# Moving ScalarE's exponentials and the upper half of the turned mix ahead of the copy of the turned weights, in the short heads of a hybrid attention and expert layer

## The chip, the cores and the metric

The kernel runs on one NeuronCore of one Trainium2 chip. The metric is the device time of one execution in microseconds (us), the median of several runs; lower is better. TensorE is written PE, VectorE DVE, ScalarE ACT, GpSimd POOL and SyncE SP, as in the profile. All engines run their own instruction queues in program order and wait for one another through semaphores only.

## What is computed

One layer over 1024 positions of width 1024. The part that matters here is the differential attention, its output norm, and the output projection that follows:

```python
# q, k: 4 heads x 2 maps x 64; v: 4 heads x 128; causal, blocks of 128 queries
s = einsum(q_block, k)                      # two maps per head
p = softmax(where(mask, s, NEG_INF))
a = p[map 0] - lam * p[map 1]
att = rms_norm(a @ v, diff_out_norm_g) * (1 - lambda_init)
sg  = rms_norm(su * (w_s @ layer_norm(sv) + b))      # spatial gating groups
h   = x + concat(att, sg) @ w_out
...
out = h + hier_moe(rms_norm(h))             # 32 experts, two per token
```

Ahead of it stands the input projection, behind it a router and the experts, which take more than half of the time.

## The kernel before

The program is written by hand, engine by engine, with one block of Python for each. After the input projection come 32 *heads*: `UNITS` lists them, query blocks t = 7, 6, ..., 0 with four heads each, so head u has query block 7 - u // 4 and looks at 128 x (t + 1) keys. Heads 16 to 31 (t from 3 down to 0) are the *short heads*: both score maps fit in one PSUM tile (`one_bank`).

A short head u goes through the engines in this way.

- PE: `both_scores(u)` writes both maps into PSUM. It takes the slot that head u - 2 used, so it waits (`slot_free`) for both exponentials of head u - 2. PE issues it two heads ahead: PE's step u begins with the scores of head u + 2.
- DVE: `maxima(u)` takes the row maxima of both maps (L1214). DVE does this two heads ahead too.
- ACT: `exponentials(u, 0)` and `exponentials(u, 1)` (L817, one map each, with the row sum; each gives two rows in the profile, an ACTIVATE and a read of its accumulator).
- DVE: `combine(u)`: the reciprocals of the sums (L1220), the factor of the second map (L1221) and the weighted difference of the maps (L1223), in `prob_small`.
- PE: `turn_weights(u)` transposes the difference into PSUM (L1514 from `prob_small`).
- ACT: `turned_out(u, 0)` copies it to SBUF (`probT_small`, L748). This is the copy of the turned weights.
- PE: `values(u)` multiplies it with v (L1651); PE issues it one head late, behind the turning of head u + 1.
- DVE: `head_out(u)` scales the result into `att` (L1230). `values(u + 1)` waits for it.

Between these steps lies the output projection of the query blocks that are already done. From head 19 on (`FIRST_OUT`) PE does a quarter of one block's projection per head: `early_out(t, j)`, j = 0 to 3, 12 matmuls of 128x512 (L1656 to L1658, where t counts blocks in the order in which they were done). Its input is the normalised mix of attention and gating, turned by PE in two parts (`turn_part`, L1514 from `att` and from `su`) and split by ACT into an upper half (`upper_part`, L748 into `mix_hi`) and by DVE into the remainder (`lower_part`, L1237 into `mix_lo`). `part_turned(u)` says in which heads: 17 and 18 for the first block, then 20 and 21, 24 and 25, 28 and 29. The turning of the second part waits on PE until the remainder of the first part is out, because both go through the same PSUM bank.

ACT also squares the mix for its norm (`sum_squares`, L839, four squares of 128x128) in the heads listed in `norm_at`, after which POOL normalises it (L558, L559, L628, L630 or L632), and it copies the output weights to an upper half (`upper_out_weights`, L748 into `wo_hi`) in heads 4 to 17, from which POOL subtracts (`lower_out_weights`, L617). DVE adds the projection's result to the residual (`residual`, L1065) in heads 20, 22, 24 and so on; the next quarter that starts a new half waits for it.

In the loop over heads, ACT's order is what the change touches.

Of the kernel before, what the change touches and what calls it, by code (L numbers as in the profile page):

```python
# [37 lines left out]
T = SEQ // P  # L38
KD = D // P
H = 4  # L40
# [28 lines left out]
TWO_MAPS = 16  # L69
# [13 lines left out]
def build(nc, x, positions, norm_mix_g, w_in, q_norm_g, k_norm_g, lambda_q1, lambda_k1, lambda_q2,  # L83
# [4 lines left out]
    with ctx:  # L88
# [178 lines left out]
        def bank(i):  # L267
            return PS[i // 2][:, BANK * (i % 2):BANK * (i % 2) + BANK]
# [115 lines left out]
        def done_groups(u):  # L384

            return sum(UNITS[w][0] // 4 + 1 for w in range(u + 1))
# [39 lines left out]
        def score_tile(u, m, n):  # L426

            start = BANK * m if one_bank(u) else 0
            return PS[score_slot(u, m)][:, start:start + n]

        def prob_of(u, m):

            return prob_small[(u - BIG) % PROBS][:, m, :] if one_bank(u) else prob[:, u % PROBS, m, :]

        def probT_of(u):

            return probT_small[:, u % 2] if one_bank(u) else probT[:, u % 2]

        def mix_buffer(t):

            return 0 if t % 2 == 0 else 1 if t < EARLY_OUT else 2

        def out_step(u):

            return divmod(u - FIRST_OUT, 4)

        def part_turned(u):

            if u in (FIRST_OUT - 2, FIRST_OUT - 1):
                return 0, u - FIRST_OUT + 2  # L450
            t, j = out_step(u)
            if u >= FIRST_OUT and j in (1, 2) and t + 1 < EARLY_OUT:
                return t + 1, j - 1
            return None
# [6 lines left out]
        def _(sp):  # L461
# [53 lines left out]
            def load_more(o, _):  # L515
                weights = sp.value_load(eidi[0:1, 1, bass.ds(o, 1)], min_val=0, max_val=NE - 1)
                sp.wait_ge(dn_used, DN * (o + NE))
                load_gate_up(o + NE, weights)
                load_down(o + NE, weights)
# [11 lines left out]
        def _(pool):  # L531
# [199 lines left out]
            def more(o, _):  # L731

                send_rows(o + NE, 1, y_more)
                pool.wait_ge(rows_turned, o + NE + 2)
                fetch_rows(o + NE + 2, 1, rows_more, idx1_set, o + NE + 1)
                pool.wait_ge(rows_more, 16 * o + 32)
                pool.wait_ge(y_more, 16 * o + 16)
# [5 lines left out]
        def _(act):  # L743
# [3 lines left out]
            def copy(dst, src):  # L747
                return nc.scalar.activation(dst, src, ACT.Copy)  # L748
# [63 lines left out]
            def exponentials(u, m):  # L812
                n = UNITS[u][0] + 1
                act.wait_ge(max_done, 2 * u + m + 1)
                if u >= PROBS:
                    act.wait_ge(a_turned, done_groups(u - PROBS))
                nc.scalar.activation(prob_of(u, m)[:, 0:P * n], score_tile(u, m, P * n), ACT.Exp,  # L817
                                     bias=nmax[:, 2 * u + m:2 * u + m + 1],
                                     accum_out=lsum[:, u, m:m + 1]).then_inc(exp_done, 1)

            def turned_out(u, group):

                w = min(4, UNITS[u][0] + 1 - 4 * group)
                act.wait_ge(a_turned, done_groups(u - 1) + group + 1)
                if u >= 2:
                    act.wait_ge(o_ready, u - 1)
                copy(probT_of(u)[:, 4 * group:4 * group + w, :],
                     bank(6)[:, 0:P * w].rearrange("p (k n) -> p k n", n=P)).then_inc(aT_done, 1)

            def sum_squares(i):  # L830

                m, t = normed[i]
                if m is su:
                    act.wait_ge(sg_gated, 2 * G if t >= T // 2 else G)
                else:
                    act.wait_ge(o_done, UNITS.index((t, H - 1)) + 1)
                act.wait_ge(inv_done, max(2 * T, 2 * T + i - 1))
                for g in range(H):
                    nc.scalar.activation(sq[:, i % 2, P * g:P * g + P], m[:, t, P * g:P * g + P], ACT.Square,  # L839
                                         accum_out=sums[:, i % 2, g:g + 1]).then_inc(sums_done, 1)  # L840

            def upper_part(t, part):

                if t == 0:
                    act.wait_ge(o_ready, BIG)
                act.wait_ge(half_turned, 2 * t + part + 1)
                copy(mix_hi[mix_buffer(t)][:, 4 * part:4 * part + 4, :], bank(5).rearrange("p (k n) -> p k n", n=P))\
                    .then_inc(half_hi_done, 1)

            def upper_mixed(t):  # L850

                act.wait_ge(mix_turned, t - EARLY_OUT + 1)
                copy(mix_hi[mix_buffer(t)][:, :, :], PS[0][:, :].rearrange("p (k n) -> p k n", n=P))\
                    .then_inc(mix_hi_done, 1)

            def upper_out_weights(kk):

                act.wait_ge(wo_in, 16)
                if kk < 4:
                    act.wait_ge(s_ready, 2 * H * (kk + 1))  # L860
                elif kk < 7:
                    act.wait_ge(a_turned, done_groups(BIG - 2 if kk == 4 else BIG - 1))
                else:
                    act.wait_ge(o_ready, BIG)
                copy(wo_hi[kk][:, :], wo_raw[:, kk, :]).then_inc(wo_hi_done, 1)
# [4 lines left out]
            for u in range(H * T):  # L870
                if TWO_MAPS <= u + 1 < H * T:
                    exponentials(u + 1, 0)
                if u + 1 < TWO_MAPS:
                    exponentials(u + 1, 1)
                turned_out(u, 0)
                if TWO_MAPS <= u + 1 < H * T:
                    exponentials(u + 1, 1)
                if u + 2 < TWO_MAPS:
                    exponentials(u + 2, 0)
                if UNITS[u][0] >= 4:  # L880
                    turned_out(u, 1)
                for kk in out_weights_at.get(u, ()):
                    upper_out_weights(kk)
                if u in norm_at:
                    sum_squares(list(norm_at).index(u))
                if part_turned(u):
                    upper_part(*part_turned(u))
            upper_mixed(EARLY_OUT)
            sum_squares(2 * T - 1)

# [159 lines left out]
        def _(dve):  # L1050
# [439 lines left out]
            def more(o, _):  # L1490
                product_out(o + NE)
                turn_rows(o + NE + 1)
                split_down(o + NE)
                hid_out(o + NE)
                split_another(o + 1)
# [429 lines left out]
```

## Time and profile before

| | us |
|---|---|
| median of 3 runs | 1159.67 |
| lowest and highest | 1156.40, 1160.37 |
| the profiled execution | 1159.18 |
| its span in the profile | 1157.0 |

The profile's span runs from the first to the last instruction of that execution; 2.2 us lie around it. All times inside the trace are counted from the start of the span. PE is busy for 91% of it. The short heads lie between about 325 and 415 us.

### The profile page before, as it was taken

How to read it: one execution, taken by the hardware profiler on the slowest of the kernel's cores; microseconds unless marked ns; L12 is line 12 of the kernel's file. 1: busy time of each engine (PE TensorE's matmuls, PEld its weight loads, DVE VectorE, ACT ScalarE, POOL GpSimd, SP SyncE). 2: the span in 40 equal slices, each digit the busy share in tenths (PEclk: the TensorE clock that was granted, in tenths of full speed). 3: DMA queues.
4: the chain of work that ended last, by engine and by line, in shares of the span. 5: the costliest groups of instructions: out<-in, count | busy, mean ns of one | idle time of the engine just before them, and what ended most of it. 6: DMA issues, size and time to landing. Idle time of an engine off the chain costs nothing.

```text
span 1157.0 us, 15241 instructions
## 1 busy us (share of the span) xinstructions
PE 1056.2 (91%) x5363; PEld 870.2 (75%) x5365; DVE 822.0 (71%) x791; ACT 672.6 (58%) x805; POOL 351.6 (30%) x448
## 2 busy tenths in 40 slices
PE   7999999989878999928999999999999999999950
PEld 6888888857757778816888888888888888888840
DVE  4322146689974443397789889899898889998936
ACT  3533133067874432234678777887787778787820
POOL 0258039940774441011122221221212212222110
PEclk9999999999999999959999999999999999999985
DMA  8312110031010101155999999999999999999929
GB/s 286 93 47 55 46 46 10 1 146 38 19 38 20 37 19 56 71 227 208 352 386 379 385 394 380 398 399 390 400 394 386 387 378 386 371 362 382 352 106 397
DMA packets 68507, 266.86 MB, mean 231 GB/s; under 512 B 17136, under 2 KB 17776, under 8 KB 51568
## 3 DMA queue, kind: packets, MB, share of 16 engines
q1 hardware_dynamic: 56480, 245.30, 55.5%
q0 software_dynamic: 9792, 16.80, 3.9%
q10 hardware_dynamic: 2192, 4.20, 0.9%
q8 instruction: 25, 0.41, 0.1%
q14 instruction: 18, 0.15, 0.0%
HBM read 259.44 MB, written 25.69 MB: 246 GB/s over the span
## 4 chain that ended last, share of the span: by engine, by line
PE 80%; DVE 8%; POOL 4%; ACT 3%; DMA 2%; issue 2%; POOLq 0%; SPq 0%; ACTq 0%; DVEq 0%
PE ps L1656 13%; PE ps L1658 13%; PE ps L1657 13%; PE ps L1838 10%; PE ps L1514 6%; PE ps L1844 5%; PE ps L1524 5%; PE ps L1526 5%; PE ps L1525 5%; PE ps L1632 2%; PE ps L1651 2%; POOL rp L597 1%; POOL inv L559 1%; PE ps L1765 1%; DVE prob L1223 1%
## 5 line engine op out<-in xcount | busy, mean ns | idle before, releaser
L748 ACT ACTIVATE ew_hi<-ew_raw 128x2048 fp32r<-128x2048 f32 x198 | 374.7, 1915 | 83.0 <-DMA ew_raw<-in_expert_w_up 51.0
L1422 DVE TENSOR_TENSOR ew_lo<-ew_raw,ew_hi 128x2048 fp32r<-128x2048 f32 x132 | 297.2, 2289 | 40.8 <-ACT ew_hi L748 39.8
L1656 PE MATMUL ps<-ew_hi,xT_hi 128*128 128x512 f32 x528 | 209.7, 397 | 2.6 <-DVE xT_lo L1440 1.5
L1658 PE MATMUL ps<-ew_hi,xT_lo 128*128 128x512 f32 x528 | 206.5, 391 | 0.0
L1657 PE MATMUL ps<-ew_lo,xT_hi 128*128 128x512 f32 x528 | 206.1, 390 | 0.0
L1430 DVE TENSOR_TENSOR ew_lo<-ew_raw,ew_hi 128x2048 fp32r<-128x2048 f32 x66 | 149.4, 2289 | 12.7 <-ACT ew_hi L748 12.5
L681 POOL COPY idx<-slots 128x1 int32 (+1 forms) x33 | 39.5, 1198 | 289.4 <-ACT y L748 289.4
L1524 PE MATMUL ps<-w_hi,hn_lo 128*128 128x512 f32 x320 | 125.9, 393 | 1.0 <-DVE hn_lo L1078 1.0
L1525 PE MATMUL ps<-w_lo,hn_hi 128*128 128x512 f32 x320 | 125.1, 391 | 0.0
L1526 PE MATMUL ps<-w_hi,hn_hi 128*128 128x512 f32 x320 | 125.0, 391 | 0.0
L1084 DVE SCALAR_TENSOR_TENSOR w_lo<-w_raw,gmix,w_hi 128x512 fp32r<-128x512 f32 x40 | 32.2, 806 | 123.6 <-ACT w_hi L760 123.6
L1656 PEld LDWEIGHTS ps<-ew_hi,xT_hi 128*128 128x128 f32 x528 | 99.5, 189 | 22.8 <-DVE xT_lo L1440 1.8
L1658 PEld LDWEIGHTS ps<-ew_hi,xT_lo 128*128 128x128 f32 x528 | 99.5, 188 | 21.5
L1657 PEld LDWEIGHTS ps<-ew_lo,xT_hi 128*128 128x128 f32 x528 | 99.7, 189 | 20.0
L1838 PE MATMUL ps<-ew_hi,actT_hi 128*128 128x512 f32 x264 | 106.1, 402 | 1.3 <-ACT y L748 1.3
L1838 PE MATMUL ps<-ew_lo,actT_hi 128*128 128x512 f32 x264 | 103.3, 391 | 0.0
L760 ACT ACTIVATE w_hi<-w_raw,gmix 128x512 fp32r<-128x512 f32 x40 | 28.8, 722 | 124.5 <-PE ps L1526 124.5
L1524 PEld LDWEIGHTS ps<-w_hi,hn_lo 128*128 128x128 f32 x320 | 60.5, 189 | 13.6 <-DVE hn_lo L1078 1.4
L748 ACT ACTIVATE xT_hi<-ps 128x1024 fp32r<-128x1024 f32 (+1 forms) x35 | 35.0, 1002 | 60.8 <-PE ps L1514 60.8
L1526 PEld LDWEIGHTS ps<-w_hi,hn_hi 128*128 128x128 f32 x320 | 60.4, 189 | 12.8
L1525 PEld LDWEIGHTS ps<-w_lo,hn_hi 128*128 128x128 f32 x320 | 60.5, 189 | 12.5
L1844 PE MATMUL ps<-ew_hi,actT_lo 128*128 128x512 f32 x264 | 65.3, 389 | 0.0
(254 smaller groups left out, 1779.0 us busy)
## 6 DMA issues: line engine op xcount, KB each, us to landing
ew_raw<-in_expert_w_gate SPq DMA_DIRECT2D x66, 1024.0 KB, 7.8
ew_raw<-in_expert_w_up SPq DMA_DIRECT2D x66, 1024.0 KB, 9.0
ew_raw<-in_expert_w_down SPq DMA_DIRECT2D x66, 1024.0 KB, 7.1
w_raw<-in_w_in SPq DMA_DIRECT2D x40, 256.0 KB, 2.7
yin<-expert_rows SPq DMA_DIRECT2D x8, 1024.0 KB, 12.2
xin<-in_x SPq DMA_DIRECT2D x8, 512.0 KB, 8.1
wo_raw<-in_w_out SPq DMA_DIRECT2D x1, 4096.0 KB, 14.1
h<-in_x SPq DMA_DIRECT2D x8, 512.0 KB, 3.3
```

Source lines behind the costliest of these rows:

```text
L748: return nc.scalar.activation(dst, src, ACT.Copy)
L1422: dve.tensor_tensor(ew_lo[:, c, :], ew_raw[:, c, :], ew_hi[:, c, :].bitcast(F32), ALU.subtract)\
L1430: dve.tensor_tensor(ew_lo[:, slot, :], ew_raw[:, slot, :], ew_hi[:, slot, :].bitcast(F32), ALU.subtract).then_inc(dn_lo_done, 1)
L1514: ins = pe.transpose(dst[:, P * b:P * b + P], src[:, P * b:P * b + P], ident[:, :])
L1524: pe.matmul(bank(t), hn_lo[:, kk, rows], w, start=(kk == 0), stop=False)
L1525: pe.matmul(bank(t), hn_hi[:, kk, rows], w_lo[:, s % RING, :], start=False, stop=False)
L1526: return pe.matmul(bank(t), hn_hi[:, kk, rows], w, start=False, stop=(kk == KD - 1))
L1656: pe.matmul(dst, hi, w_hi, start=first, stop=False)
L1657: pe.matmul(dst, hi, w_lo, start=False, stop=False)
L1658: return pe.matmul(dst, lo, w_hi, start=False, stop=last)
L1838: pe.matmul(bank(6 + b), actT_hi[:, kk, :], by_row(w, GU + kk // 2, down_slot(i, kk // 2))[:, kk % 2, cols], start=(kk == 0 and w is ew_hi ...
L1844: ins = pe.matmul(bank(6 + b), actT_lo[:, kk, :], by_row(ew_hi, GU + kk // 2, down_slot(i, kk // 2))[:, kk % 2, BANK * b:BANK * b + BANK], ...
```

## The change

In the step of head u (15 to 30) ACT does the second exponential of head u + 1 right behind the first one, and the upper half of the turned mix right behind that, where a head has one. The copy of the turned weights of head u follows, and what came between it and these two steps stays in its order behind it. The other engines' programs are the same. One line of the file is gone, so lines behind it are numbered one lower after the change.

```diff
             for u in range(H * T):
                 if TWO_MAPS <= u + 1 < H * T:
                     exponentials(u + 1, 0)
+                    exponentials(u + 1, 1)
                 if u + 1 < TWO_MAPS:
                     exponentials(u + 1, 1)
+                if part_turned(u):
+                    upper_part(*part_turned(u))
                 turned_out(u, 0)
-                if TWO_MAPS <= u + 1 < H * T:
-                    exponentials(u + 1, 1)
                 if u + 2 < TWO_MAPS:
                     exponentials(u + 2, 0)
                 if UNITS[u][0] >= 4:
...
                 if u in norm_at:
                     sum_squares(list(norm_at).index(u))
-                if part_turned(u):
-                    upper_part(*part_turned(u))
```

ACT's queue in heads 17 and 18 before: `prob_small2` is head 18, `prob_small0` head 19, `probT_small` the turned weights of heads 17 and 18, `mix_hi0` the two parts of the first block's mix.

```order
L817 ACTIVATE prob_small2_113,lsum_87<-ps1,nmax_86 128x512
L748 ACTIVATE probT_small_114<-ps3 128x512
L817 ACTIVATE prob_small2_113,lsum_87<-ps1,nmax_86 128x512
L748 ACTIVATE wo_hi7_134<-wo_raw_125 128x1024
L748 ACTIVATE mix_hi0_116<-ps2 128x512
L817 ACTIVATE prob_small0_111,lsum_87<-ps0,nmax_86 128x512
L748 ACTIVATE probT_small_114<-ps3 128x512
L817 ACTIVATE prob_small0_111,lsum_87<-ps0,nmax_86 128x512
L839 ACTIVATE sq_84,sums_82<-su_106 128x128 x4
L748 ACTIVATE mix_hi0_116<-ps2 128x512
```

The same two heads on ACT with the change:

```order
L817 ACTIVATE prob_small2_113,lsum_87<-ps1,nmax_86 128x512 x2
L748 ACTIVATE mix_hi0_116<-ps2 128x512
L748 ACTIVATE probT_small_114<-ps3 128x512
L748 ACTIVATE wo_hi7_134<-wo_raw_125 128x1024
L817 ACTIVATE prob_small0_111,lsum_87<-ps0,nmax_86 128x512 x2
L748 ACTIVATE mix_hi0_116<-ps2 128x512
L748 ACTIVATE probT_small_114<-ps3 128x512
L839 ACTIVATE sq_84,sums_82<-su_106 128x128 x4
```

The second exponential stands directly behind the first, and each part of `mix_hi0` has moved from behind the copy of the weights and the work that follows it to the place ahead of that copy.

ACT's queue in heads 20 and 21 before, the second block's mix (`mix_hi1`), with the exponentials of heads 21 (`prob_small2`) and 22 (`prob_small0`):

```order
L817 ACTIVATE prob_small2_113,lsum_87<-ps0,nmax_86 128x384
L748 ACTIVATE probT_small_114<-ps3 128x384
L817 ACTIVATE prob_small2_113,lsum_87<-ps0,nmax_86 128x384
L839 ACTIVATE sq_84,sums_82<-su_106 128x128 x4
L748 ACTIVATE mix_hi1_117<-ps2 128x512
L817 ACTIVATE prob_small0_111,lsum_87<-ps1,nmax_86 128x384
L748 ACTIVATE probT_small_114<-ps3 128x384
L817 ACTIVATE prob_small0_111,lsum_87<-ps1,nmax_86 128x384
L748 ACTIVATE mix_hi1_117<-ps2 128x512
```

And with the change:

```order
L817 ACTIVATE prob_small2_113,lsum_87<-ps0,nmax_86 128x384 x2
L748 ACTIVATE mix_hi1_117<-ps2 128x512
L748 ACTIVATE probT_small_114<-ps3 128x384
L839 ACTIVATE sq_84,sums_82<-su_106 128x128 x4
L817 ACTIVATE prob_small0_111,lsum_87<-ps1,nmax_86 128x384 x2
L748 ACTIVATE mix_hi1_117<-ps2 128x512
L748 ACTIVATE probT_small_114<-ps3 128x384
```

Here the squares of the norm, which stood ahead of the first part of `mix_hi1`, now stand behind it and behind the copy.

## Rows read from the trace of the kernel before

**Rows 1.** Who waited for whom on PE, 320 to 415 us: total, times, longest.

```profile
PE ps L1514 <- DVE mix_lo L1237: 2.8, 4, 1.4
PE ps L1632 <- ACT prob_small L817: 2.8, 8, 0.5
PE ps L1651 <- DVE att L1230: 2.8, 5, 1.2
PE ps L1514 <- DVE prob_small L1223: 1.9, 2, 1.5
PE ps L1656 <- DVE h L1065: 0.5, 1, 0.5
```

**Rows 2.** Timeline, PE, head 23: start, length, what [idle before <- releaser].

```profile
368.95 0.83 PE L1651 MATMUL ps<-v,probT_small 128*128 128x128 f32 x6
370.26 0.39 PE L1632 MATMUL ps<-qk_hi,qk_lo 64*128 64x256 f32 x2 [0.47 <-ACT prob_small L817]
```

**Rows 3.** Timeline, ACT, the same stretch and the next copy.

```profile
369.15 0.49 ACT L748 ACTIVATE probT_small<-ps 128x384 f32<-128x384 f32 x1 [3.03 <-PE ps L1514]
369.54 0.57 ACT L817 ACTIVATE prob_small<-ps,nmax 128x384 f32<-128x384 f32 x1
...
371.27 0.46 ACT L817 ACTIVATE prob_small<-ps,nmax 128x256 f32<-128x256 f32 x1
...
374.29 0.49 ACT L748 ACTIVATE probT_small<-ps 128x384 f32<-128x384 f32 x1 [2.46 <-PE ps L1514]
```

**Rows 4.** Timeline, heads 20 and 21, the mix on ACT, DVE and PE.

```profile
352.81 0.60 PE L1514 MATMUL ps<-ident,att 128*128 128x128 f32 x4
358.64 0.58 ACT L748 ACTIVATE mix_hi<-ps 128x512 fp32r<-128x512 f32 x1
359.25 0.69 DVE L1237 TENSOR_TENSOR mix_lo<-ps,mix_hi 128x512 fp32r<-128x512 f32 x1 [4.96 <-ACT mix_hi L748]
360.00 0.66 PE L1514 MATMUL ps<-ident,su 128*128 128x128 f32 x4 [1.35 <-DVE mix_lo L1237]
```

**Rows 5.** Timeline, heads 17 and 18, DVE, POOL and PE.

```profile
333.34 7.09 POOL L617 TENSOR_TENSOR wo_lo<-wo_raw,wo_hi 128x1024 fp32r<-128x1024 f32 x3 [1.24 <-ACT wo_hi L748]
339.10 0.66 PE L1514 MATMUL ps<-ident,su 128*128 128x128 f32 x4 [0.66 <-DVE mix_lo L1237]
339.15 1.29 DVE L1221 SCALAR_TENSOR_TENSOR mixc<-lsum,lam,linv 128x1 f32<-128x1 f32 x1
340.48 0.75 DVE L1223 SCALAR_TENSOR_TENSOR prob_small<-prob_small,mixc 128x512 f32<-128x512 f32 x1
341.28 0.66 PE L1514 MATMUL ps<-ident,prob_small 128*128 128x128 f32 x4 [1.53 <-DVE prob_small L1223]
```

**Rows 6.** Timeline, head 21, POOL and DVE side by side.

```profile
360.19 1.04 POOL L628 TENSOR_TENSOR su<-su,inv 128x512 f32<-128x512 f32 x1
360.65 0.60 DVE L1221 SCALAR_TENSOR_TENSOR mixc<-lsum,lam,linv 128x1 f32<-128x1 f32 x1
361.28 1.74 DVE L1223 SCALAR_TENSOR_TENSOR prob_small<-prob_small,mixc 128x384 f32<-128x384 f32 x1
361.31 1.30 POOL L630 TENSOR_TENSOR su<-su,gsgu 128x512 f32<-128x512 f32 x1
```

**Rows 7.** Timeline, PE: waits of heads 21 and 26.

```profile
364.20 0.94 PE L1651 MATMUL ps<-v,probT_small 128*128 128x128 f32 x6 [0.22 <-DVE att L1230]
390.38 0.44 PE L1514 MATMUL ps<-ident,prob_small 128*128 128x128 f32 x2 [0.35 <-DVE prob_small L1223]
390.97 0.71 PE L1651 MATMUL ps<-v,probT_small 128*128 128x128 f32 x4 [0.15 <-DVE att L1230]
```

**Rows 8.** Windows: PE, PEld, DVE, ACT, POOL busy us (x instructions), granted clock, DMA share, GB/s.

```profile
342.00:343.00 1.00, 0.59 (x3) 0.59 (x4) 0.35 (x2) 1.00 (x2) 0.00 (x0) 0.55 0.07 16
...
348.00:349.00 1.00, 1.00 (x4) 0.72 (x4) 0.57 (x2) 0.00 (x0) 0.58 (x1) 0.54 0.00 0
349.00:350.00 1.00, 1.00 (x6) 0.82 (x5) 0.00 (x0) 0.00 (x0) 0.00 (x0) 1.00 0.00 0
```

## The prediction

> **What bounds the kernel now.** I read the waits of PE over the short heads first, then the timelines of PE, ACT, DVE and POOL side by side there, then the granted clock. PE is busy for 91% of the span, so what can be gained is the time in which it stands still. The waits view lists that for the short heads by cause [rows 1]: 2.8 us in eight waits of the score matmuls for an exponential, 2.8 in four waits of the second part of the mix for the remainder of the first, 2.8 in five waits of `values` for DVE's scaled heads, 1.9 in two waits of the turning for the combined maps, and 0.5 for the residual. The two largest that ACT's order makes are the first two.
>
> The first is seen in head 23 [rows 2]: PE has done `values` at 369.78 and starts the next scores at 370.26, after 0.47 us of waiting. ACT shows why [rows 3]: the first exponential of head 24 was done before, but the second stands behind the copy of the turned weights, which starts at 369.15 after 3.03 us of idleness and only when PE has turned them. It runs from 369.54 on, and its slot in PSUM is free only then. The second is seen in heads 20 and 21 [rows 4]: PE turns the attention part at 352.81, ACT copies it at 358.64, almost six microseconds later and after the copy of head 20's weights, the second exponential and the squares, DVE's remainder runs at 359.25, and PE, which wanted to turn the other part, gets it at 360.00 after 1.35 us. Everywhere else in these heads ACT has idle time of 2.5 to 3 us ahead of each copy [rows 3], so the moved instructions fit into time that is idle now.
>
> **The scores' waits.** Nothing is added or dropped; sixteen exponentials and eight copies change places. The second exponential of head u + 1 needs only its maximum, which DVE takes ahead of the difference of head u, and PE cannot turn head u before that difference. So it runs in the idle time ahead of the copy. Between two copies, 369.15 and 374.29, lie 5.14 us [rows 3]. ACT needs 0.39 of it for the copy (to 369.54), 1.73 for one exponential and the four squares of a norm (369.54 to 371.27), 0.5 for the other exponential and, in some heads, 0.6 for an upper half [rows 4]: some 3.2 us. The exponentials end about 2 us ahead of the copy, and the scores come after that copy's turning: no wait is left. The eight waits give 2.8 us. If I am wrong on the slack, the lower bound is zero here; 2.8 is the upper one.
>
> The first moved exponential, in head 15, has the least room, since the heads there follow faster. If it does not fit, the price is its own length, once: 0.57 us at 384 columns [rows 3], a little more at its 512. I take zero.
>
> **The mix.** With the change the upper half is copied as soon as PE has turned the part. In head 20 that is at about 353.4 (352.81 + 0.60), 0.5 on ACT and 0.69 on DVE bring the remainder to about 355, and PE wants the second part three microseconds later: the wait of 1.35 goes, as do the like ones of heads 25 and 29, which with it make 2.8 less the 0.66 of head 18, so 2.1 us [rows 1, 5]. The new order makes the copy of the weights wait behind the upper half, and so for PE's turning of the part. That turning stands ahead of the turning of the weights on PE's own queue, and from head 20 on twelve matmuls lie between the two, so nothing queues up. In heads 17 and 18 there are none between; the upper half then has the 0.6 us in which PE turns the weights, and takes 0.5. The price, if it is late, is at most 0.5 us in each of two heads. I take zero.
>
> **Heads 17 and 18, where less comes.** Head 18 has the longest waits: 0.66 us for the remainder and 1.53 for the difference [rows 5]. With the change the upper half comes about 2 us earlier: it no longer stands behind the copy of the weights and the second exponential (0.49 and 0.57 in rows 3) and a copy of output weights twice as wide. So the remainder, which let PE go on at 339.10, is out by about 337, and the 0.66 goes. But the difference of head 18 gains little by it. Its factor (L1221) is a tiny operation that took 1.29 us and ended at 340.44, where POOL's three subtractions end (333.34 + 7.09 = 340.43); the next, L1223, took its plain 0.75 with POOL idle [rows 5]. Head 21 shows what happens if POOL has a further operation waiting [rows 6]: L1221 is held until POOL's L628 ends at 361.23, then L1223 is held through L630, taking 1.74. With the change L1221 would come at about 337, be held to the end of the second subtraction (about 338.1), and L1223 would be held through the third, to end 0.5 us behind it, near 341.0. That is 341.23 before, so 0.2 to 0.3 us come of it, and PE's 0.66 and 1.53 us become one wait of about 2.1. The other bound is that DVE gets in twice between the subtractions: then L1223 ends near 339.1 and 2.1 us are gained. Rows 6 are the very pattern (L1221 let in, L1223 arriving just after, POOL's next one in flight), so I take 0.3.
>
> The Trainium skill, "SBUF — State Buffer", "Who interferes with whom", has a rule that speaks against a gain here: a DVE instruction with two SBUF inputs contends with a POOL instruction that reads SBUF, and whichever issues first keeps the shared ports for the whole instruction. The third subtraction would be issued before L1223, so by the rule the term is 0.3 and the sum below stays; if DVE were served in between, it would be 2.1. Rows 6 agree with the rule.
>
> **The waits that follow from these.** Head 21's `values` wait of 0.22 and head 26's 0.35 and 0.15 [rows 7] come from differences that start late, behind a late remainder, and are then held by POOL. With the remainder three microseconds earlier they go: 0.7 us. The wait for the residual, 0.5 us once [rows 1], stays: it is in head 31, where no scores lie between the end of a quarter and the start of the next, and the heads with scores cover it (the first pair of score matmuls alone takes 0.39 [rows 2], and two more pairs and the masks follow). What stays too are the first three waits of the 2.8 us for DVE's scaled heads (heads 16 to 18), which hang on the maxima, not on ACT.
>
> **The sum.** 2.8 + 2.1 + 0.3 + 0.7 = 5.9 us. Behind the short heads PE stays on the path into the expert stage, and what follows starts from PE's results, so it moves up by as much. The profiled execution took 1159.18 us, of which the span is 1157.0: 1159.18 - 5.9 = 1153.3. The median of the runs is 0.5 above that execution, within their spread of 4 us; I say 1153.4.
>
> **What the clock adds.** The granted clock falls from 2.4 to 1.2 GHz soon after head 18's stall, at about 342.1 (0.55 in that microsecond), and is back at about 348.9 [rows 8]. PE is busy throughout, so the 6.8 us at half clock cost about 3.4. With the change the stall of head 18 is about as long, one wait in place of two. So I leave the fall where it is. Should it stay away, 3.4 us more are gained.
>
> **The rivals.**
>
> The clock does not fall: 5.9 + 3.4 = 9.3, 1149.9 us. For it: the stall may be near the edge, since the wait of 1.2 us for a scaled head a few microseconds earlier did not bring it down [rows 1]. Against it: the difference of head 18 still has to wait for POOL. If DVE is also served between the subtractions, another 1.8 come off: 1148.1. Together 0.2.
>
> The waits come back under another name: PE's scores no longer wait, but the next quarter then waits for the residual, whose cover was partly the wait that is gone. The residual wait is 0.5 us without scores in between [rows 1]; if it takes the place of the eight score waits, only 3.1 of the 5.9 are left: 1156.1. Against it: only one step in four starts with such a wait. 0.13.
>
> It ends slower: the differences now start earlier, while POOL is normalising, and are held there as in head 21, where L1221 and L1223 together took 2.3 us, some 1.5 more than free [rows 6]. There are nine normalisations in the short heads. This decides from where the difference comes later than PE can turn it: the hold has to use up the twelve matmuls that PE does in between and the turning (from 360.66 to 363.98, 3.3 us in head 21 [rows 4, 7]) and then cost more than 1 us in each of nine heads, so that 5.9 are eaten and 3.5 more. Full holds with no cover would give 9 x 1.5 - 5.9 = 7.6 us, 1166.8. Against it: a difference is needed only a head after it can start. 0.04.
>
> The forecast itself gets 0.63.
>
> **How the numbers follow.** About 0.3%, 3.5 us, is what a measurement of this kernel can tell from no change. The forecast and the clock's case are beyond it, and the case of waits under another name lies at 3.1, just within; leaving some of the forecast's own spread to that side, faster gets 0.80, the same 0.15, slower 0.05. The likeliest case has 1152 to 1155 for its own. The range reaches down to the clock's case, 1148.5, and up to the renamed waits with half a microsecond of spread and a little more, 1157.0.
>
> **What would show it.** In the profile after: no score matmul waits for an exponential from head 20 on; the second part of the mix never waits for the remainder there; ACT's idle time ahead of the copies is shorter by the second exponential; L1223 of head 18 still ends about half a microsecond behind POOL's third subtraction; the window of low clock is there, a little earlier. Wrong it would be if the scores wait for the residual or for DVE instead, if L1223 of head 18 ends near 339, or if the clock stays up.

## The result, and the profile after

The changed kernel takes 1149.69 us (median of 5 runs, 1147.46 to 1149.81); the kernel before, over 5 runs, 1157.26. The ratio is 0.9917, 95% interval 0.9901 to 0.9933: 0.83% faster, 9.6 us with 7.8 to 11.5 for an interval. The two medians, which rest on five runs each, are 7.6 us apart, the spans of the two profiled executions 9.7. The time lies in the forecast range, but by the ratio the gain is 1.6 times the 5.9 us of the sum: the waits that were forecast went, and their price was wrong. The profiled execution took 1149.37 us.

```profile
span 1147.3 us, 15242 instructions
```

Who waited for whom on PE, 315 to 405 us, after (before: [rows 1]; lines are one lower now):

```profile
PE ps L1650 <- DVE att L1229: 2.4, 3, 1.2
PE ps L1513 <- DVE prob_small L1222: 1.8, 1, 1.8
PE ps L1513 <- ACT probT L748: 1.8, 2, 1.0
PE ps L1513 <- DVE prob L1222: 1.4, 3, 0.6
PE ps L1655 <- DVE h L1064: 0.5, 1, 0.5
```

The waits for `probT` and `prob` belong to the heads ahead of 16 and are the same before (1.8 and 1.4 us from 315 us on). The eight waits for an exponential and the four for the remainder of the mix are gone, and with them the two 0.2 us waits for scaled heads and the 0.4 one for a difference. What is left of DVE's scaled heads are the three waits of heads 16 to 18, as forecast. Head 23 on PE (before: [rows 2]) goes from `values` to the scores without a pause:

```profile
366.40 0.83 PE L1650 MATMUL ps<-v,probT_small 128*128 128x128 f32 x6
367.16 0.39 PE L1631 MATMUL ps<-qk_hi,qk_lo 64*128 64x256 f32 x2
```

Heads 20 and 21 on ACT, DVE and PE (before: [rows 4]):

```profile
352.92 0.61 PE L1513 MATMUL ps<-ident,att 128*128 128x128 f32 x4
352.94 0.56 ACT L817 ACTIVATE prob_small<-ps,nmax 128x384 f32<-128x384 f32 x1
353.50 0.57 ACT L817 ACTIVATE prob_small<-ps,nmax 128x384 f32<-128x384 f32 x1
354.05 0.59 ACT L748 ACTIVATE mix_hi<-ps 128x512 fp32r<-128x512 f32 x1
354.67 0.69 DVE L1236 TENSOR_TENSOR mix_lo<-ps,mix_hi 128x512 fp32r<-128x512 f32 x1 [0.27 <-ACT mix_hi L748]
356.63 0.49 ACT L748 ACTIVATE probT_small<-ps 128x384 f32<-128x384 f32 x1 [1.99 <-PE ps L1513]
358.26 0.61 PE L1513 MATMUL ps<-ident,su 128*128 128x128 f32 x4
```

The two exponentials and the upper half end 2 us ahead of the copy, and the remainder (to 355.36) 2.9 us ahead of the second turning. Head 18 (before: [rows 5]):

```profile
335.18 7.47 POOL L617 TENSOR_TENSOR wo_lo<-wo_raw,wo_hi 128x1024 fp32r<-128x1024 f32 x3 [0.60 <-ACT wo_hi L748]
339.52 0.83 DVE L1220 SCALAR_TENSOR_TENSOR mixc<-lsum,lam,linv 128x1 f32<-128x1 f32 x1
340.39 2.81 DVE L1222 SCALAR_TENSOR_TENSOR prob_small<-prob_small,mixc 128x512 f32<-128x512 f32 x1
340.80 0.61 PE L1513 MATMUL ps<-ident,su 128*128 128x128 f32 x4
343.25 0.66 PE L1513 MATMUL ps<-ident,prob_small 128*128 128x128 f32 x4 [1.84 <-DVE prob_small L1222]
```

The factor L1220 is let in between two of POOL's subtractions, and the difference L1222 is held through the third: it ends at 343.20, 0.55 us behind POOL's 342.65. PE's two waits have become one of 1.84. The granted clock (before: [rows 8]) falls behind it as before, but for 3.4 us in place of 6.8:

```profile
344.00:345.00 1.00, 0.62 (x3) 0.62 (x4) 0.99 (x4) 1.00 (x5) 0.00 (x0) 0.72 0.07 16
345.00:346.00 1.00, 1.00 (x6) 1.00 (x6) 0.94 (x2) 1.00 (x7) 0.21 (x1) 0.50 0.00 0
...
347.00:348.00 1.00, 1.00 (x9) 0.56 (x6) 0.00 (x0) 0.00 (x0) 0.92 (x2) 0.58 0.00 0
348.00:349.00 1.00, 1.00 (x5) 0.82 (x5) 0.90 (x2) 0.00 (x0) 0.92 (x2) 1.00 0.00 0
```

**Where the time came from.** PE turns the weights once per head, so the interval from one such row of PE's timeline to the next is the length of a head, with no pricing of waits in it. These are the turnings of heads 19 and 31, before and then after:

```profile
350.11 0.60 PE L1514 MATMUL ps<-ident,prob_small 128*128 128x128 f32 x4
412.82 0.27 PE L1514 MATMUL ps<-ident,prob_small 128*128 128x128 f32 x1
```

```profile
350.64 0.60 PE L1513 MATMUL ps<-ident,prob_small 128*128 128x128 f32 x4
404.88 0.27 PE L1513 MATMUL ps<-ident,prob_small 128*128 128x128 f32 x1
```

In us:

| from turning head to turning head | before | after | difference |
|---|---|---|---|
| 16 to 18 | 10.87 | 10.33 | 0.54 |
| 18 to 19 | 8.83 | 7.39 | 1.44 |
| 19 to 31 | 62.71 | 54.24 | 8.47 |

These are 10.45 us. In the profiled executions 2.5 us were lost ahead of head 15, where nothing was changed. Some 1.1 of them are lost by 242 us already, and the other 1.4 come where the later execution was at 1.2 GHz for 3.4 us near 246 us and the earlier one was not (before, then after):

```profile
246.00:247.00 1.00, 1.00 (x4) 0.43 (x3) 0.96 (x2) 0.89 (x1) 0.60 (x2) 1.00 1.00 414
```

```profile
246.00:247.00 1.00, 1.00 (x6) 1.00 (x6) 1.00 (x2) 0.00 (x0) 0.99 (x4) 0.50 1.03 422
```

Behind the heads 1.8 us were gained. So the spans differ by 9.7. The clock's 1.4 us in the short heads (the row from 18 to 19) and the 1.4 near 246 us cancel in them; 9.0 of the 10.45 us are the other two rows.

### The profile page after: what moved, and what is told of

The parts are those of the page before. It is cut to its first block, busy times and chain, and to the rows that moved or that the text cites. A ratio compares the mean times of both kernels' runs of the same rounds, so it can differ in the third digit from the quotient of the medians.

```text
span 1147.3 us, 15242 instructions
## 1 busy us (share of the span) xinstructions
PE 1053.7 (92%) x5364; PEld 871.0 (76%) x5365; DVE 822.0 (72%) x791; ACT 672.8 (59%) x805; POOL 357.7 (31%) x448
## 4 chain that ended last, share of the span: by engine, by line
PE 82%; DVE 8%; POOL 4%; ACT 3%; DMA 2%; issue 1%; POOLq 0%; SPq 0%; ACTq 0%; DVEq 0%
PE ps L1655 13%; PE ps L1657 13%; PE ps L1656 13%; PE ps L1837 11%; PE ps L1513 6%; PE ps L1843 5%; PE ps L1523 5%; PE ps L1525 5%; PE ps L1524 5%; PE ps L1650 2%; PE ps L1631 2%; POOL rp L597 2%; POOL inv L559 1%; PE ps L1764 1%; DVE prob L1222 1%
```

## The experiments

The theory after the result (A): the waits that went are the forecast ones, and each cost more than the idle time that the waits view lists for it on PE's matmul row. The rival (B): they cost what is listed, and the rest is the clock. Two runs take the halves of the change apart, four change what stands around head 18's stall, two repeat profiles, two seek a better kernel. Their ratios are to runs of the kernel before on the same chip.

**The second exponential alone.**

```diff
                     exponentials(u + 1, 0)
+                    exponentials(u + 1, 1)
...
                 turned_out(u, 0)
-                if TWO_MAPS <= u + 1 < H * T:
-                    exponentials(u + 1, 1)
```

> Only the second exponential is moved; the upper half of the mix stays behind the copy and the squares. Theory A (a wait on PE costs more than the idle time listed for it, because the work around it no longer overlaps; about 0.1 us more for a wait of the scores, 0.4 to 0.5 more for a wait of the mix): the eight waits of the scores for an exponential go, 2.8 us listed and about 3.5 by the intervals between turnings; of the mix waits some 1.6 us listed stay, since the upper half comes only half a microsecond earlier. 4 to 5 us faster than before. Theory B (a wait costs what is listed, and what came on top in the changed kernel was the clock): 3.5 us by the intervals, and the rest only where the low clock is shorter.

Measured: 1154.07 us, ratio 0.9963 (0.9948 to 0.9977), 4.3 us.

**The upper half of the mix alone.**

```diff
+                if part_turned(u):
+                    upper_part(*part_turned(u))
                 turned_out(u, 0)
...
-                if part_turned(u):
-                    upper_part(*part_turned(u))
```

> Only the upper half of the mix is moved; the second exponential stays behind the copy. Theory A: the mix waits of heads 21, 25 and 29 go, 2.2 us listed, and the intervals that hold them shrink by 2.2 plus three times 0.4 to 0.5; the scores still wait for the exponential, now in ten heads, 3.5 us listed. 3 to 4 us faster than before. Theory B: these intervals shrink by 2.2 us and no more; 2 us faster, plus or minus the clock.

Measured: 1153.52 us, ratio 0.9959 (0.9946 to 0.9972), 4.7 us, more than either theory had said. The times alone do not tell A from B, the intervals do. Heads 19 to 31 take 62.71 us before, 58.79 with the exponential alone, 58.75 with the mix alone and 54.24 with both: 3.9 and 4.0 us each, of 8.5. What the one half leaves is what the other still costs: 4.5 us each. Listed on PE's matmul row in that stretch are 3.8 us (ten waits) where the exponential still waits, and 2.6 where the mix does (1.8, 0.4 and 0.4). PE, 349 to 411 us, mix alone and then exponential alone:

```profile
PE ps L1632 <- ACT prob_small L817: 3.8, 10, 0.5
```

```profile
PE ps L1513 <- DVE mix_lo L1236: 1.8, 3, 1.1
PE ps L1513 <- DVE prob_small L1222: 0.4, 1, 0.4
PE ps L1650 <- DVE att L1229: 0.4, 2, 0.2
```

So ten waits for an exponential cost 4.5 us with 3.8 listed, 0.07 more each, and the mix waits with what follows them cost 4.5 with 2.6 listed. The clock has no part in it: in these executions, as in the first two profiles, it is at 2.4 GHz all through heads 20 to 31. That is A for this stretch. Head by head, with the exponential alone the interval from 20 to 21 is 6.89 against 5.38 after, 1.51 for a listed 1.12; from 24 to 25 it is 5.53 against 4.87, 0.66 for 0.25.

What is missing shows on the row of weight loads of the kernel before, in head 21, beside [rows 4] (PEld, 360 to 361 us):

```profile
360.00 0.42 PEld L1514 LDWEIGHTS ps<-ident,su 128*128 128x128 f32 x4 [1.53 <-DVE mix_lo L1237]
360.59 0.19 PEld L1656 LDWEIGHTS ps<-wo_hi,mix_hi 128*128 128x128 f32 x1 [0.18 <-DVE h L1065]
```

The wait is 1.53 us here against 1.35 on the matmul row, whose idle time starts only at the modelled end of the matmul before. Then a second wait of 0.18 appears that the matmul row hides under the turning's length: DVE, late with the remainder, is late with the residual as well, and the projection waits for that. In the changed kernel the projection follows the turning by 0.36 us (358.26 to 358.62), here by 0.60. Waits of the PEld row over heads 19 to 31, before:

```profile
PEld ps L1632 <- ACT prob_small L817: 4.8, 10, 0.7
PEld ps L1514 <- DVE mix_lo L1237: 2.7, 3, 1.5
PEld ps L1651 <- DVE att L1230: 0.8, 2, 0.5
PEld ps L1514 <- DVE prob_small L1223: 0.8, 1, 0.8
PEld ps L1656 <- DVE h L1065: 0.5, 3, 0.2
```

These are 9.6 us, where the matmul row lists 5.7 for the same kinds of wait, none of it for these three waits for the residual, and 8.5 went. Left out are 1.1 us for which the view names no releaser; 1.2 such us stand there after the change too. The row shows ten waits for an exponential, of which the matmul row shows eight: in two heads the wait lay wholly under the matmul's modelled end. It does not give the price either: with the mix alone it lists 5.7 us for the ten exponentials that cost 4.5, with the exponential alone 4.6 for the mix waits that cost 4.5.

**POOL's last subtraction one head later.** ACT's copy of those weights moves with it, and PE waits for the subtractions in two steps. The changed kernel, with

```diff
-        out_weights_at = {..., 16: (5, 6), 17: (7,)}
+        out_weights_at = {..., 16: (5, 6), 18: (7,)}
...
-                if j == 0:
-                    if t == 0:
-                        pe.wait_ge(wo_lo_done, KD)
+                if t == 0 and j < 2:
+                    pe.wait_ge(wo_lo_done, 4 * (j + 1))
+                if j == 0:
```

> The changed kernel, with the copy of the last output weights and POOL's subtraction of it one head later, so that POOL has nothing in flight when head 18's difference is formed. If DVE was held by POOL there: the wait of PE for that difference falls from 1.8 us to under 0.5, about 2 us faster than the changed kernel, and 1.7 or so more if the clock then stays at 2.4 GHz. If the difference is late for another reason: no change of that wait.

Measured: 1143.92 us, ratio 0.9877 (0.9861 to 0.9893), some 4.6 us better than the changed kernel by the two ratios. Head 18 on POOL, DVE and PE:

```profile
334.47 5.14 POOL L617 TENSOR_TENSOR wo_lo<-wo_raw,wo_hi 128x1024 fp32r<-128x1024 f32 x2 [0.59 <-ACT wo_hi L748]
338.80 0.83 DVE L1220 SCALAR_TENSOR_TENSOR mixc<-lsum,lam,linv 128x1 f32<-128x1 f32 x1
339.67 0.75 DVE L1222 SCALAR_TENSOR_TENSOR prob_small<-prob_small,mixc 128x512 f32<-128x512 f32 x1
342.90 2.64 POOL L617 TENSOR_TENSOR wo_lo<-wo_raw,wo_hi 128x1024 fp32r<-128x1024 f32 x1 [3.29 <-ACT wo_hi L748]
```

L1222 takes its plain 0.75 us in place of 2.81, PE no longer waits for it, and from head 17 to head 18 it is 3.74 us in place of 5.74. POOL was the cause: the length of L1222 itself is what changed. The clock stays at 2.4 GHz in the short heads, and from head 18 to 19 it is 5.86 us in place of 7.39. These two intervals are 3.5 of the 4.6 us by which the profiled spans differ; the rest lies outside the short heads.

**Matmuls without use in the stall.** The changed kernel, with eight more matmuls on PE, whose result nobody reads:

```diff
+                    if group == 0 and u == FIRST_OUT - 1:
+                        pe.wait_ge(wo_lo_done, 4)
+                        for kk in range(4):
+                            for b in range(2):
+                                pe.matmul(bank(4), mix_hi[mix_buffer(0)][:, kk, :],
+                                          wo_hi[kk][:, BANK * b:BANK * b + BANK], start=True, stop=True)
```

> The changed kernel, with eight matmuls of 128x512 without use on PE in head 18, into a PSUM bank that is free then, in the time in which PE waits for the difference. If PE's idleness there is what brings the clock down: the window of 1.2 GHz behind head 18 is gone, and 1.5 to 2 us are gained on the changed kernel although PE does more. If the clock falls for another reason: the window stays, and the time is the same or 0.3 us longer.

Measured: 1146.35 us, ratio 0.9895 (0.9881 to 0.9910), 2.5 us better than the changed kernel by the ratios, with overlapping intervals. PE there, and the clock behind it:

```profile
341.65 2.07 PE L1734 MATMUL ps<-wo_hi,mix_hi 128*128 128x512 f32 x8
343.77 0.66 PE L1513 MATMUL ps<-ident,prob_small 128*128 128x128 f32 x4
```

```profile
345.00:346.00 1.00, 1.00 (x10) 0.88 (x10) 0.93 (x4) 1.00 (x8) 0.00 (x0) 1.00 0.00 0
```

From head 17 to 18 it is 5.78 us, as without them (5.74), so the extra matmuls are free; from 18 to 19 it is 5.89 in place of 7.39. So it is PE's idleness in head 18 that brings the clock down there, and 3.4 us at 1.2 GHz cost 1.5 us.

**Both kernels profiled once more.**

> The kernel before, profiled once more. Behind head 18 the granted clock was at 1.2 GHz for 6.8 us in its first profile and for 3.4 us in those of the changed kernel. If the shorter fall belongs to the change, 6.8 us come back here; if its length is a matter of the execution, 3.4 us or none can stand here, and the interval from turning head 18 to turning head 19 is then about 7.3 us in place of 8.8.

> The changed kernel, profiled once more. The intervals between turnings of heads 19 to 31 add up to 54.2 us again, within 0.2, since nothing waits there; the length of the low clock behind head 18 is 3.4 us if it belongs to the change, and may be 6.8 or none if it is a matter of the execution.

Measured: 1158.96 us before and 1149.28 after, one run each. After, the intervals come back: 54.26 us for heads 19 to 31, 7.33 from 18 to 19, one stretch of low clock. Before, half of the low clock comes back in another place: from 18 to 19 it is now 7.29 us (8.83 at first), but from 20 to 21 it is 9.03 (7.50), so that heads 19 to 31 take 64.21. The wait for the remainder in head 21, and the clock behind it:

```profile
358.26 0.66 PE L1514 MATMUL ps<-ident,su 128*128 128x128 f32 x4 [1.34 <-DVE mix_lo L1237]
```

```profile
359.00:360.00 1.00, 1.00 (x3) 0.81 (x4) 0.96 (x2) 0.00 (x0) 0.92 (x2) 0.51 0.50 201
360.00:361.00 1.00, 1.00 (x3) 0.77 (x3) 1.00 (x1) 0.00 (x0) 0.85 (x1) 0.50 0.00 0
```

So the position is a matter of the execution, but both profiles of before have 6.8 us of low clock in the short heads and both of after have 3.4, some 1.5 us less of time. That this is a gain of the change is not shown. Two profiles each are few, and both of after have the further 3.4 us near 246 us that both of before lack, at a wait of PE of 2.0 us that all four have: up to 1100 us all four have the same 37.5 us at 1.2 GHz. The mean granted clock of whole runs does not tell the kernels apart either, 0.966 to 0.971 in eleven runs before and 0.967 to 0.969 in five after.

**DVE's scaled heads ahead of the maxima.** The changed kernel, with

```diff
+                if one_bank(u):
+                    head_out(u - 2)
                 if u + 2 < H * T and one_bank(u + 2):
                     maxima(u + 2)
...
-                if u >= 2:
+                if u >= 2 and not one_bank(u):
                     head_out(u - 2)
```

> The changed kernel, with DVE scaling head u - 2 ahead of the maxima of head u + 2 in the short heads. By the waits view, the three waits of PE for scaled heads in heads 16 to 18 (1.2, 0.8 and 0.5 us) go: 2.4 us less than the changed kernel if what they hold up is on the path. If the maxima, 0.3 us later each, or the difference of head 18, which POOL holds, end last instead, 0 to 1 us less, and PE's wait for that difference grows by what the others lost.

Measured: 1148.51 us, ratio 0.9910 (0.9896 to 0.9924): no difference from the changed kernel that these runs resolve. The three waits go, 2.4 us, and the wait for head 18's difference grows by 1.8 of it (0.22 and 0.75 us are L1220's and L1222's plain lengths):

```profile
338.57 1.39 DVE L1220 SCALAR_TENSOR_TENSOR mixc<-lsum,lam,linv 128x1 f32<-128x1 f32 x1
340.00 2.80 DVE L1222 SCALAR_TENSOR_TENSOR prob_small<-prob_small,mixc 128x512 f32<-128x512 f32 x1
342.85 1.12 PE L1515 MATMUL ps<-ident,prob_small 128*128 128x128 f32 x4 [3.67 <-DVE prob_small L1222]
```

The low clock is 6.8 us long here, without the wait of head 21, but it begins at about 340.9 inside the wait, and from head 18 to 19 it is 7.34 us as in the changed kernel. What low clock costs depends on what PE does in it.

**Both of these on top of the change.**

> The changed kernel with the last subtraction on POOL one head later and DVE's scaled heads ahead of the maxima. If both stand on the path one after the other: the 2.4 us of the scaled heads come on top of what the later subtraction gives, 1141 to 1142 us where the later subtraction alone has 1143.9. If the difference is then late for want of the maxima or of the exponentials: no gain over the later subtraction alone.

Measured: 1145.65 us, ratio 0.9880 (0.9864 to 0.9896), not better than the later subtraction alone. The difference now comes early enough to meet the second subtraction; its factor L1220 is held, PE waits 1.61 us for the difference, and the low clock is back for 3.4 us:

```profile
336.13 1.38 DVE L1220 SCALAR_TENSOR_TENSOR mixc<-lsum,lam,linv 128x1 f32<-128x1 f32 x1
```

**Two subtractions in head 18, with and without DVE's new order.** As above, with

```diff
-        out_weights_at = {..., 16: (5, 6), 18: (7,)}
+        out_weights_at = {..., 16: (5,), 18: (6, 7)}
```

> The changed kernel with the last two subtractions on POOL in head 18, and DVE's scaled heads ahead of the maxima. If POOL's subtractions are what holds head 18's difference wherever it falls: PE's wait for it goes below 0.8 us although the difference comes 3 us earlier than in the changed kernel, the clock stays up behind head 18, and 14.75 us from turning head 16 to turning head 19 become 12 to 13; 1141 to 1143 us. If something else holds it: the wait stays at 1.6 us.

> The same two subtractions in head 18, with DVE's order as in the changed kernel. Control for the run above: with one subtraction moved there was no wait for head 18's difference any more, so a second one gives nothing: 14.2 us from turning head 16 to turning head 19 again, 1143 to 1145 us; more only if the subtractions that are now late make a quarter of the projection wait, which would show as a wait of its first matmul.

Measured: 1142.76 us with DVE's order (ratio 0.9861, 0.9841 to 0.9880) and 1142.98 without (0.9853, 0.9836 to 0.9870). With it, head 18's difference is not held at all:

```profile
332.74 2.56 POOL L617 TENSOR_TENSOR wo_lo<-wo_raw,wo_hi 128x1024 fp32r<-128x1024 f32 x1 [0.57 <-ACT wo_hi L748]
335.34 0.22 DVE L1220 SCALAR_TENSOR_TENSOR mixc<-lsum,lam,linv 128x1 f32<-128x1 f32 x1
335.60 0.75 DVE L1222 SCALAR_TENSOR_TENSOR prob_small<-prob_small,mixc 128x512 f32<-128x512 f32 x1
```

From turning head 16 to turning head 19 it is 11.09 us (12 to 13 were expected), against 14.18 without DVE's order and 17.72 in the changed kernel, and the clock stays up there in both. The control did as expected, 14.18 us with two moved subtractions and 14.19 with one. The 3.1 us between the two show in the two profiled executions (1140.31 and 1143.64 us), but not in the medians of four runs each, whose intervals overlap; why not stays open. Both are faster than the kernel before and the changed one.

## Why the prediction was right or wrong

The scores' waits: right that they go, and the slack of 2 us is there. They went from ten heads, not eight. The term was 2.8; it measured 3.9 alone and 4.5 on top of the mix. The step that failed is the one that took the idle time listed on the matmul row for the cost, "The eight waits give 2.8 us": the row hid two of the ten waits and about 0.07 us of each.

The mix: right that the waits go, including the remainder 2.9 us ahead where three were said. The terms were 2.1 and 0.7 for what follows from late remainders; together 2.8; without these waits 4.5 us more are gained on top of the exponential's half. Here too the price was taken from the matmul row's idle time, 2.6 us of it in the run with the exponential alone. The wait for the residual that hung on the late remainder was not seen at all, since the turning's row covers it.

Heads 17 and 18: the mechanism was right to the detail, L1221 let in, L1223 held through the third subtraction and ending half a microsecond behind it. The term was 0.3 and measured 0.5. The Trainium skill, "SBUF — State Buffer", "Who interferes with whom", states that a DVE instruction with two SBUF inputs contends with a POOL instruction that reads SBUF. The traces agree: moving the subtraction takes L1222 from 2.81 to 0.75 us.

The clock: "I leave the fall where it is" put the clock's term at nothing, and in the short heads that was wrong by 1.4 us. The fall stayed, but the low clock there became half as long, 6.8 to 3.4 us in two profiles of each kernel. The forecast asked what the stall of head 18 does and overlooked that the removed 1.35 us wait of head 21 can bring the clock down as well, as it did in the second profile of before. In the first one all 6.8 us lay behind head 18, and with the exponential alone a wait of 1.12 us in head 21 left the clock up; so why the change shortens it, if it does, stays open. The case in which it stays up altogether did not come: that its 1149.9 us lie so near the 1149.69 measured is luck.

The sum: 5.9 forecast for the short heads; 8.5 in heads 19 to 31 (where 5.6 were forecast), 1.4 from 18 to 19 and 0.5 ahead of that measured, 10.4. What was lost ahead of the short heads and gained behind them, 2.5 and 1.8 us, was not forecast and nearly cancels. Waits under another name, the second rival, did not come: the one wait for the residual on the matmul row is 0.54 us, against 0.47 before. The slower rival did not either: the differences of heads 19 to 31 have no wait on PE. Moving head 15's exponential cost nothing: PE's turning from head 15 to 16 takes 4.14 us in both.

Open: why the part behind the short heads, from the turning of the first mix after them to the end of the span, takes 743.9 us in both profiles of the kernel before and 742.1 and 742.4 in those of the changed one. With the mix alone it is 742.0, with the exponential alone 743.4, so in these single profiles the gain goes with the mix. Open too: the 1.1 us lost ahead of 242 us, and the low clock near 246 us.

## What to carry to other kernels

Price a wait of TensorE by the interval from one such instruction to the next, in a pass with the wait and in one without. The idle time on the matmul row starts at a modelled end, and missed two of ten waits and a third of the cost here (5.7 of 8.5 us); the row of weight loads shows all the waits, but 9.6 us of them. An exponential whose inputs are ready belongs ahead of a copy that waits for the engine it would release. When a stall goes, look at the next two stalls and at the granted clock, over the whole span: 3.4 us of low clock cost 1.5 us here, and what went in the short heads stood elsewhere in the same profiles.

## What the runs showed of the hardware

The factor of a head, a small operation of VectorE (0.22 us of work), that met a running subtraction of POOL waited to its end, 1.39 us in the run with the scaled heads first, and its successor, 0.04 us later, was then held through POOL's next one, 2.80 us for 0.75. Eight matmuls of 128x512 in a 1.84 us stall cost TensorE nothing (5.78 us from turning to turning against 5.74) and kept its clock at 2.4 GHz there, which was worth 1.5 us from head 18 to 19. A wait of TensorE of 2.0 us near 245 us went with a fall to 1.2 GHz in the two profiles of the changed kernel and not in the two of the kernel before.
